# How four stages of an encoder layer meet, and two kinds of product issued twice in the attention

### What is the reference?

```python
def encoder_layer(x, c, ..., past):
    sh1, sc1, gt1, sh2, sc2, gt2, sh3, sc3, gt3 = jnp.split(silu(c) @ w_cond + b_cond, 9, axis=-1)
    x = post_norm(x, swiglu(modulate(x, sh1, sc1), ...), 1.0 + gt1, 0.5, ln1_g, ln1_b)
    h = modulate(x, sh2, sc2)
    rq, rk, rv, rg, aq, ak, av, iq, ik, iw = mixer_inputs(h, pos, w_in)
    o_ret = retention(...)                      # chunks of 64
    o_att = dsa_attend(aq, iq, iw, pos, k, v, ik, topk=256)
    x = post_norm(x, concat(o_ret, o_att) @ w_out, 1.0 + gt2, 1.0, ln2_g, ln2_b)
    x = post_norm(x, swiglu(modulate(x, sh3, sc3), ...), 1.0 + gt3, 0.5, ln3_g, ln3_b)

def dsa_attend(q, iq, iw, qpos, k, v, ik, topk):
    s = einsum('bqhd,bsd->bqhs', iq, ik) * 64 ** -0.5
    index_score = einsum('bqh,bqhs->bqs', iw, relu(s))      # then the chunk-causal limit
    _, idx = lax.top_k(index_score, topk)
    logits = einsum('bqhd,bqkhd->bqhk', q, k[idx]) * 64 ** -0.5
    return einsum('bqhk,bqkhd->bqhd', softmax(logits), v[idx])
```

### What was edited?

It has two parts.

How stages meet:
- The columns by which the second stage scales and shifts its input are computed in the first stage, and its first two tiles are loaded there, ahead of the last stores.
- In the third stage, keys and values are loaded as tiles come to need them: 2 tiles at the start, the others in pairs within the order of the work. Before, all 17 were issued first, and the queries of the index scores of the third tile and later ones stood behind them in the same queue.
- The last tile's norm of the third stage is no longer finished within it: its root, scaling and stores are issued at the start of the fourth stage, after that stage's first loads. The fourth stage takes its tiles in the order of `TILES`, and its small table of norm columns is loaded first and not after nine tiles. The norm's buffers are kept from the third stage to the fourth.

In the attention, each index score product of a prompt tile and each mask product is issued twice, one directly after the other, into the same place with `start=True`, so that the result is the same.

```diff
@@ ffn_stage, SyncE
             if which == 2:
+                e.dma_start(out=LC[:], in_=A["lnc2"]).then_inc(*hit(s + "_lc", 0, 16))
                 for t in range(9):
-                    e.dma_start(out=H[:, 13 + t, 0:1024], in_=x_bf[t * 128:(t + 1) * 128, :]).then_inc(...)
+                    e.dma_start(out=H[:, 13 + t, 0:1024], in_=rows_of(x_bf, tile[t])).then_inc(...)
+                c.tail_sp(e)
...
-            else:
-                e.dma_start(out=LC[:], in_=A["lnc2"]).then_inc(*hit(s + "_lc", 0, 16))
+            if which == 2:
+                e.wait_ge(*at("c_x", NT - 1))
...
                 if st[0] == "d":
                     t = st[1]
+                    if t == 12 and which == 1:
+                        for j in range(2):
+                            e.wait_ge(*at(s + "_ns%d" % j, j))
+                            normalised(c, e, j)
@@ ffn_stage, GpSimd and ScalarE
+            if which == 2:
+                c.tail_pool(e)
...
+            if which == 2:
+                c.tail_act(e)
@@ ffn_stage, VectorE
+                    if st[1] == 5:
+                        e.wait_ge(*own(s + "_mod"))
+                        e.wait_ge(*at("u_lc", 0))
+                        input_columns(e, c.XG[:], c.XH[:], c.LC, 3, s + "_modc")
@@ second_stage, SyncE
             load(e, 0)
-            for i, (dst, src) in enumerate(((LC, "lnc1"), (GC, "gc"), (CMASK, "cmask"), (ACOS, "acos"), (ASIN, "asin"))):
+            load(e, 1)
+            for i, (dst, src) in enumerate(((GC, "gc"), (CMASK, "cmask"), (ACOS, "acos"), (ASIN, "asin"))):
                 e.dma_start(out=dst[:], in_=A[src]).then_inc(*hit("b_cn", i, 16))
             for b in range(4):
                 e.dma_start(out=S0[b][:], in_=A["sret"][b].rearrange("h k v -> k h v")).then_inc(*hit("b_s0", b, 16))
-            load(e, 1)
@@ load(e, t)
-            e.dma_start(out=NBI[t % 2][:], in_=c.NS[t * 128:(t + 1) * 128, :]).then_inc(...)
+            if t >= 2:
+                normalised(c, e, t)
@@ second_stage, VectorE
-            e.wait_ge(*at("b_cn", 4))
-            ...
-            e.tensor_tensor(out=XH[:], in0=XH[:], in1=c.MODT[:, 24:32, :], op=ALU.add).then_inc(*hit("b_c0"))
-            e.wait_ge(*own("b_c0"))
@@ third_stage, SyncE
-            for t in range(NT):
-                e.dma_start(out=KT[:, t, :, :].rearrange("p a b -> p (a b)"), in_=c.ATS[t][:, 512:1024]).then_inc(...)
-                e.wait_ge(*at("c_one", 0))
-                e.dma_start(out=V[:, t, :, 0:64], in_=c.VTS[t].rearrange("p (h d) -> p h d", d=64)).then_inc(...)
-                if t == 3:
-                    gate_rows(c, e, GB, 0, "c_gb")
-                    ...
+            kv = [0]
+            keys(e, kv, 2)
+            gate_rows(c, e, GB, 0, "c_gb")
+            ...
             ikload(e, 0)
             ikload(e, 1)
             for st in order:
...
                     if r + 2 < NT:
                         iload(e, r + 2)
+                    keys(e, kv, (TILES[r] | 1) + 1 if st[1] < 16 else 16)
+                    if st[1] == 16:
+                        keys1(e, 16)
...
-            store(e, NT - 1)
+            c.tail_sp = lambda e: store(e, NT - 1)
+
+        def keys1(e, t):
+            e.dma_start(out=KT[:, t, :, :].rearrange("p a b -> p (a b)"), in_=c.ATS[t][:, 512:1024]).then_inc(...)
+            e.wait_ge(*at("c_one", 0))
+            e.dma_start(out=V[:, t, :, 0:64], in_=c.VTS[t].rearrange("p (h d) -> p h d", d=64)).then_inc(...)
@@ third_stage, TensorE
                         if t < 16:
-                            ins = e.matmul(bank[:, par, 0:n], lhsT=iq[rows, i, :],
-                                           rhs=IKT[rows, c0 // 128:(c0 + n) // 128, :].rearrange("p a b -> p (a b)"), start=True, stop=True)
+                            for again in range(2):
+                                ins = e.matmul(bank[:, par, 0:n], lhsT=iq[rows, i, :],
+                                               rhs=IKT[rows, c0 // 128:(c0 + n) // 128, :].rearrange("p a b -> p (a b)"), start=True, stop=True)
...
-                            e.matmul(bank[:, par, :], lhsT=mask, rhs=NB4[:].rearrange("p a b -> p (a b)"), start=True, stop=True)
+                            for again in range(2):
+                                e.matmul(bank[:, par, :], lhsT=mask, rhs=NB4[:].rearrange("p a b -> p (a b)"), start=True, stop=True)
@@ third_stage, ScalarE and GpSimd
-            normalise(e, NT - 1)
+            c.tail_act = lambda e: normalise(e, NT - 1)
...
+            c.tail_pool = last_tile
+
+        def last_tile(e):
+            constants(e, NT - 1)
             affine(e, NT - 1)
...
-        fence(c)
+        fence(c, keep=("c_res", "c_n1", "c_var", "c_root", "c_rs", "c_n", "c_nb", "c_p", "c_x", "c_ns0", "c_ns1", "c_xs0", "c_xs1"))
```

More of the change, by code:

```diff
@@ L199, with rows_of @@
 SUBS = [[(0, 512), (512, 512), (1024, 128)], [(0, 512), (512, 512)]]
+def rows_of(ap, t):
+    return ap[t * 128:(t + 1) * 128, :]
 def by_vector(t):
@@ L246, in ffn_items, with __init__ @@
     return items
+class Norm:
+    def __init__(self, c, es):
+        self.GB = c.sb(es, "GB", [128, 2, D])
+        self.LNG = c.sb(es, "LNG", [128, D])
+        self.LNB = c.sb(es, "LNB", [128, D])
+        self.T = [c.sb(es, "T%d" % i, [128, D]) for i in range(2)]
+        self.XR = [c.sb(es, "XR%d" % i, [128, D]) for i in range(2)]
+        self.XO = [c.sb(es, "XO%d" % i, [128, D]) for i in range(2)]
+        self.st = [c.sb(es, "st%d" % i, [128, 2, 6]) for i in range(2)]
+        self.mv = [c.sb(es, "mv%d" % i, [128, 4]) for i in range(2)]
 def gate_rows(c, e, GB, i, name):
@@ L261, in ffn_stage @@
     order = ffn_order(which)
+    tile = list(range(NT)) if which == 1 else TILES
     s = "u" if which == 1 else "w"
@@ L275, in ffn_stage @@
         S = [sb("S%d" % i, [128, 512]) for i in range(2)]
[L276 to L282, removed]
+        if which == 1:
+            NR = Norm(c, es)
+        else:
+            NR = c.NR
+        GB, LNG, LNB, T, XR, XO, st_, mv = NR.GB, NR.LNG, NR.LNB, NR.T, NR.XR, NR.XO, NR.st, NR.mv
+        NB = [sb("NB%d" % i, [128, D], BF16) for i in range(2 if which == 1 else 0)]
         XB = [sb("XB%d" % i, [128, D], BF16) for i in range(3)]
         XF = sb("XF", [128, 8, 128])
-        st_ = [sb("st%d" % i, [128, 2, 6]) for i in range(2)]
-        mv = [sb("mv%d" % i, [128, 4]) for i in range(2)]
         c5 = sb("c5", [128, 8, 5])
@@ L334, in sp @@
                     t = st[1]
+                    if t == 12 and which == 1:
+                        for j in range(2):
+                            e.wait_ge(*at(s + "_ns%d" % j, j))
+                            normalised(c, e, j)
+                    if t == 0 and which == 2:
+                        for j in range(2):
+                            e.wait_ge(*own("c_xs%d" % j))
+                        e.wait_ge(*at("c_res", NT - 1))
                     if t >= 2:
                         e.wait_ge(*at(s + "_res", t - 2))
-                    e.dma_start(out=XR[t % 2][:], in_=x_res[t * 128:(t + 1) * 128, :]).then_inc(*hit(s + "_xr%d" % (t % 2), t, 16))
+                    e.dma_start(out=XR[t % 2][:], in_=rows_of(x_res, tile[t])).then_inc(*hit(s + "_xr%d" % (t % 2), t, 16))
                     if t >= 1:
@@ L347, in store @@
             dst = c.XS if which == 1 else A["y"]
-            e.dma_start(out=dst[t * 128:(t + 1) * 128, :], in_=XO[t % 2][:]).then_inc(*hit(s + "_xs%d" % (t % 2), t, 16))
+            e.dma_start(out=rows_of(dst, tile[t]), in_=XO[t % 2][:]).then_inc(*hit(s + "_xs%d" % (t % 2), t, 16))
         def item(e, key):
@@ L358, in xload @@
             name = "sw_" + s + "xb%d" % t if t < 9 else "sw_" + s + "xc%d" % (t % 3)
-            e.dma_start(out=dst, in_=x_bf[t * 128:(t + 1) * 128, :]).then_inc(*hit(name, t, 16))
+            e.dma_start(out=dst, in_=rows_of(x_bf, tile[t])).then_inc(*hit(name, t, 16))
         def affine(e, i):
@@ L429, in act @@
                         if t == 1:
-                            e.wait_ge(*at(s + "_mod", 0))
+                            e.wait_ge(*at(s + "_mod", 0 if which == 1 else "xh"))
                         xfree(e, t)
@@ L491, in dve @@
                             e.wait_ge(*own(s + "_xmD"))
-                        e.tensor_tensor(out=by_sequence(XF[:], t), in0=by_sequence(TPB[ntr[t]], t), in1=columns(XG, t),
+                        e.tensor_tensor(out=by_sequence(XF[:], tile[t]), in0=by_sequence(TPB[ntr[t]], tile[t]), in1=columns(XG, tile[t]),
                                         op=ALU.mult).then_inc(*hit(s + "_xf"))
                         e.wait_ge(*own(s + "_xf"))
-                        e.tensor_tensor(out=by_sequence(xmT[:, :, l0:l0 + 128], t), in0=by_sequence(XF[:], t),
-                                        in1=columns(XH, t), op=ALU.add).then_inc(*hit(s + "_xmD", t))
+                        e.tensor_tensor(out=by_sequence(xmT[:, :, l0:l0 + 128], tile[t]), in0=by_sequence(XF[:], tile[t]),
```

(68 more changed lines are left out.)

47 lines of the change are left out of this document (17 added, 30 removed).

### What does the profiler show before the change?

The page is one execution under the profiler, slowest core; times in us unless marked ns, Lnnn a source line. Parts: engine busy times, 40 slices in busy tenths (PEclk is TensorE's granted clock), DMA queues, the critical chain, the costliest instruction groups (busy, mean ns, idle before and its releaser), DMA issues.

```text
span 2610.1 us, 41658 instructions; the slowest of 8 cores (2584.1 to 2610.1 us)
## 1 busy us (share of the span) xinstructions
PE 1999.1 (77%) x12864; PEld 996.8 (38%) x13091; DVE 994.0 (38%) x1856; ACT 928.2 (36%) x1571; POOL 903.0 (35%) x1498
## 2 busy tenths in 40 slices
PE   1999999874788888136777787878745199999997
PEld 1545444432344444002233334533322045544443
DVE  0212431122344444237666664155432132253224
ACT  1221421111244444136666664366543031141111
POOL 1001441124355566235543333134452201053015
PEclk9999999987899999556667666576656599999998
DMA  9577558774777785721011025701011547534402
GB/s 168 95 116 117 123 117 145 115 170 128 164 184 171 180 175 115 149 54 34 27 35 43 29 58 117 143 31 37 27 45 61 132 90 124 101 117 98 80 17 97
DMA packets 215076, 262.91 MB, mean 101 GB/s; under 512 B 119871, under 2 KB 148292, under 8 KB 213582
## 3 DMA queue, kind: packets, MB, share of 16 engines
q0 software_dynamic: 54896, 112.75, 27.9%
q1 hardware_dynamic: 159966, 147.48, 19.0%
HBM read 302.65 MB, written 76.56 MB: 145 GB/s over the span
## 4 chain that ended last, share of the span: by engine, by line
PE 51%; issue 11%; POOL 10%; DVE 9%; DMA 8%; ACT 6%; SPq 4%; DVEq 0%; POOLq 0%; ACTq 0%
PE p_pA L611 12%; PE p_pB L617 12%; PE p_pY L663 7%; PE p_Gb L878 6%; PE p_P L1583 3%; DMA s_XR<-xin 2%; PE p_P L1521 2%; DMA s_BIG<-w_condP 2%; PE p_P L1519 2%; POOL s_XO L370 1%; PE p_Yc L1459 1%; ACT s_E L1609 1%; ACT s_JA L1602 1%; POOL s_Tc L1801 1%; POOL s_T L368 1%
## 5 line engine op out<-in xcount | busy, mean ns | idle before, releaser
L611 PE MATMUL p_pA<-s_BIG 128*128 128x512 bf16 (+1 forms) x1710 | 360.2, 351 | 21.7 <-ACT s_S L457 7.5
L617 PE MATMUL p_pB<-s_BIG 128*128 128x512 bf16 (+1 forms) x1732 | 358.8, 348 | 1.5
L663 PE MATMUL p_pY<-s_WD,s_H 128*128 128x512 bf16 x1464 | 325.6, 381 | 19.8 <-DVE s_T L540 14.8
L526 DVE TENSOR_TENSOR s_H<-s_S,p_pB 128x512 bf16<-128x512 f32 (+1 forms) x220 | 133.4, 608 | 532.9 <-PE p_pB L617 523.0
L457 ACT ACTIVATE s_S<-p_pA 128x512 f32<-128x512 f32 (+1 forms) x220 | 117.2, 534 | 524.0 <-PE p_pA L611 524.0
L1679 DVE TENSOR_SCALAR_CACHE_REDUCE s_JD<-s_I,s_BS 128x256 bf16<-128x256 f32 (+14 forms) x270 | 235.9, 874 | 167.4 <-POOL s_BS L1773 157.9
L1602 ACT ACTIVATE s_JA<-s_I,s_BS 128x256 bf16<-128x256 f32 (+14 forms) x270 | 222.1, 822 | 160.4 <-POOL s_BS L1773 92.2
L1609 ACT ACTIVATE s_E<-p_P 128x1024 bf16<-128x1024 f32 x153 | 155.8, 1018 | 234.8 <-PE p_P L1521 161.9
L611 PEld LDWEIGHTS p_pA<-s_BIG 128*128 128x128 bf16 x1760 | 158.7, 99 | 184.9 <-issue 28.8
L617 PEld LDWEIGHTS p_pB<-s_BIG 128*128 128x128 bf16 x1760 | 160.1, 98 | 168.8 <-issue 4.9
L663 PEld LDWEIGHTS p_pY<-s_WD,s_H 128*128 128x128 bf16 x1496 | 145.7, 98 | 193.3 <-issue 23.2
(11 more groups left out here) (199 smaller groups left out, 2773.2 us busy)
## 6 DMA issues: line engine op xcount, KB each, us to landing
s_BIG<-f1gu POOLq DMA_DIRECT2D x44, 512.0 KB, 8.4
s_BIG<-f2gu POOLq DMA_DIRECT2D x44, 512.0 KB, 6.1
s_BIG<-w_condP POOLq DMA_DIRECT2D x36, 512.0 KB, 10.5
ct_scratch<-s_PO SPq DMA_DIRECT2D x40, 256.0 KB, 3.5
s_XR<-xin SPq DMA_DIRECT2D x17, 512.0 KB, 8.3
xs_scratch<-s_XO SPq DMA_DIRECT2D x17, 512.0 KB, 3.9
s_TAB<-k_rtab SPq DMA_DIRECT2D x17, 512.0 KB, 6.9
s_XRc<-xs_scratch SPq DMA_DIRECT2D x17, 512.0 KB, 4.0
```

Of the source, the lines that this page charges most:

```text
L526: e.tensor_tensor(out=H[:, st[2], s0:s0 + sn], in0=S[m % 2][:, 0:sn], in1=pB[m % 2][:, 0:sn], op=ALU.mult).then_inc(*hit(s + "_h", m))
L611: ins = e.matmul(pA[m % 2][:, 0:sn], lhsT=w[:, 0, kc, :], rhs=xmT[:, kc, s0:s0 + sn], start=(kc == 0), stop=(kc == 7))
L617: ins = e.matmul(pB[m % 2][:, 0:sn], lhsT=w[:, 1, kc, :], rhs=xmT[:, kc, s0:s0 + sn], start=(kc == 0), stop=(kc == 7))
L663: ins = e.matmul(pY[half][:, :], lhsT=H[:, f, l0:l0 + 128], rhs=WD[:, f, half * 512:(half + 1) * 512], start=(f == 0), stop=(f == NFC - 1))
```

### How long did it take before?

| | before |
|---|---|
| median of 3 executions | 2602.86 us (2597.04 to 2604.36) |
| the profiled execution, its own time | 2611.38 us |
| its span on the slowest core (core 2) | 2610.1 us |
| spans of the eight cores | 2584.1 to 2610.1 us |
| PE busy | 1999.1 us (77%), 12864 matmuls |
| DVE, ACT, POOL busy | 994.0, 928.2, 903.0 us |
| DMA packets | 262.91 MB |

### What happened to the run time?

The kernel now needs 1.3% less time.

The changed kernel takes 2566.63 us, median of 4 executions, against 2601.66 us; the ratio is 0.9868, 95% interval 0.9847 to 0.9889. So it is faster by about 35 us, a third of the 105 us that were forecast. All ratios here leave out executions in which one die ran disturbed at a lower clock; medians of all executions contain them.

The account below looks back on a forecast made before the run. TensorE was taken as idle at stage borders and as the busiest engine, at a low clock, in the attention; 85 us off at borders and 20 us for doubled products: 2603 - 85 - 20 = 2498 us, range 2410 to 2590.

Parts of the forecast that it names:

- the four terms of the sum: Savings forecast at three stage borders, 40, 30 and 15 us, and 20 us in the attention from products issued twice.
- The start of the projection: Second stage's start: TensorE waits 23.1 us for a tile whose columns come late; only 15 us counted off.
- the price of the late states: Second stage's start: recurrent states that GpSimd waits for land late too, so only 15 of 23.1 us were counted.
- The start of the attention: Third stage: TensorE waits 43.5 us for the third tile's index weights, queued behind 17 key and value loads; 40 us off.
- with two loaded first, they land early: Third stage: with two key and value tiles loaded first, the third tile's index weights land early; 40 us off.
- The start of the second feed-forward: Fourth stage's start: waits of 23.9 us for the first tile and 16.7 us for VectorE shrink; 30 us off.
- norm and columns leave that path: Fourth stage's start: the last norm and the columns no longer hold TensorE, but weights must still be fetched; 30 us off.
- The doubled products: Attention: 220 us more busy time at today's clock, but a clock of some 0.85 expected; 20 us off.
- the products that others wait for come sooner: Attention: at the higher clock TensorE is as busy as before and delivers awaited products sooner; 20 us off.
- the 26 us laid on the middle stretch: Attention: 26 us more on 82.09 busy of 100 makes 108 us at clock 0.66, taking 84 us at 0.85.
- The way to the other side: Attention: clock stays near 0.66, some 15% more for 900 us (135 us), about 2650 us; slower by over 0.3% 0.11.

### Why was the prediction right in its direction and wrong in its size?

The forecast was 2498 us (2410 to 2590); the kernel takes 2566.63 us, a ratio of 0.9868 (0.9847 to 0.9889) to 2601.66 us. The direction was right and the time is within the range, but of the 105 us forecast 35 came: each of the four terms of the sum was too large, and two of them came to nothing. That the time fell into the range all the same says little, as the range was 180 us wide.

**The main cause.** The whole gain comes from how the stages meet. With the joins alone, each product issued once, the ratio is 0.985 (0.9805 to 0.9895), the same within its interval as with both parts (0.9868); with the doubling alone it is 1.003 (1.0016 to 1.0043). On the slowest core's trace 22.6 us are gained where the attention begins and 19.4 us between the last attention tile's norm and the first product of the second feed-forward, of 44.5 us in all (single executions; the medians differ by 35 us). The parts of the joins were not run one by one, so how the gain divides among them is read from the traces.

**The start of the projection: forecast 15 us, got 1.7.** The step that failed was the price of the late states: they were named and taken as 8 of the 23 us, and they took back nearly all of it. The columns had been waited for 23.1 us, and the first product did start 23.4 us earlier (639.17 in place of 662.52 us). But 16.2 us of new waiting for GpSimd gave that back: its rotated queries stood behind four copies of the samples' recurrent states, which waited 33.86 us for loads and are needed only by the last tile. The forecast named these loads and still counted 15 us. With the copies moved to the fifth tile the ratio was 0.9806 (0.9785 to 0.9826), some 16 us less than with the change alone, and the wait for GpSimd was gone. The Trainium skill, "TensorE: Matmul & The Clock Gate", section "Architectural detail: the array is 16× 32×32, not 1× 128×128", says that TensorE's queue can pull weight loads ahead, while GpSimd's is strictly first in, first out on each of its cores. The trace agrees: the first rotated query began at 673.67 us, just as the four copies (2.29 us from 671.41 us on) ended.

**The start of the attention: forecast 40 us, got 22.6.** The step that failed was "with two loaded first, they land early". 15 loads for other purposes (gate rows, norm rows, the samples' index keys) stood still ahead of the third tile's index weights, and TensorE still waited 20.4 us for these weights, where it had waited 43.5. With those loads moved behind, the ratio stayed at 0.9863 (0.9839 to 0.9886): the wait for the third tile's weights fell to 8.9 us, but GpSimd then waited for the fourth tile's, and its part of the second tile's bisection stood behind that in its order until 1104.74 us, about as in the changed kernel (1103.26 us).

**The start of the second feed-forward: forecast 30 us, got 19.4.** The step that failed was "norm and columns leave that path": the columns left it, of the norm only a part did. The tile loads still could not start until 15.7 us after the last tile's norm began (20.4 us before the change). The timeline of all engines after the change at that place:

```profile
2013.94 1.23 DVE L1761 TENSOR_TENSOR s_T<-p_P,s_GB 128x1024 f32<-128x1024 f32 x1 [8.94 <-PE p_P L1628]
...
2020.51 0.26 POOL L1840 TENSOR_SCALAR s_mv<-s_mv 128x1 f32<-128x1 f32 x1 [0.17 <-POOL s_mv L1838]
2020.74 2.34 POOL L1852 TENSOR_TENSOR s_T<-s_T,s_LNG 128x1024 f32<-128x1024 f32 x1
...
2023.22 2.34 POOL L1854 TENSOR_TENSOR s_XO<-s_T,s_LNB 128x1024 f32<-128x1024 f32 x1
...
2025.63 0.32 SPq L1450 DMA_DIRECT2D x_scratch<-s_XO  x1
...
2029.61 6.84 SPq L332 DMA_DIRECT2D s_H<-n_scratch  x9
...
2041.85 1.01 PE L638 MATMUL p_tp<-s_identb,s_H 128*128 128x128 bf16 x8 [28.02 <-DMA s_H<-n_scratch]
...
2051.18 1.06 PE L653 MATMUL p_pA<-s_xmT,s_RING 128*128 128x512 bf16 x2 [4.32 <-ACT s_xmT L465]
```

Only the last tile's store was moved behind the tile loads. The store of the tile before it still stands ahead of the fence in SyncE's order, and GpSimd scales and shifts that tile only after it has had the last tile's root (2020.51 us), so the store goes out at 2025.63 and the nine tile loads from 2029.61 us on. So the last norm's root is still on the path. The tiles then land slowly: TensorE gets its first one at 2041.85 us, 12.2 us after the loads began, where it took 3.5 us before the change (2058.57 to 2062.03 us). What is new is that the first weights are issued ahead of the tiles, from 2016.40 us on, where they followed them before (2059.15 us); the transfer engines are full (share 1.04 from 2030 to 2051 us). That the store holds the loads and that the weights slow them is read from the order of the code and the traces; neither was run apart.

**The doubled products: forecast 20 us gained, got nothing.** With the doubling alone the kernel was 8 us slower. The clock did what was forecast in kind: in the attention it rose from 0.64 to 0.79, where 0.85 had been assumed, so that TensorE was about as busy as before (660 us in place of 645 of 913). The copies were priced too high: 220 us at the clock of before, where they added 102 us of work at full clock, 157 us at 0.65 (and the 26 us laid on the middle stretch stood on no row; 220 us spread over the 913 us are 24 in each 100). What failed was the further step, "the products that others wait for come sooner", taken as 20 us. The higher clock was spent on the copies. In the attention, the products that weren't doubled did get shorter (the logit products 121.8 us with both parts against 144.1 us with the joins alone, the weighted score sums 103.0 against 127.1 us), and the doubled ones longer in sum (masks 183.9 against 127.0 us, index scores 118.3 against 93.3 us): 46 us given back in these two groups and 82 us added. The logits stand behind their doubled mask, and ScalarE waited no less for them (172.7 us with both parts, 161.5 us with the joins alone). From the first tile's norm to the last one's it comes to 820.8 us with the copies and 818.2 us with the joins alone. With each product issued four times the kernel took 2616.68 us, 50 us more than with each issued twice: TensorE had come to 0.99 of full clock and 93 to 95% busy in two stretches of 150 us of the attention, and nothing more could be paid in that way there. What a higher clock would be worth here without the copies isn't shown, as no run has the one without the other.

**The way to the other side**, a clock that stays near 0.66, didn't come about.

### What carries over to other kernels?

A wait that is taken away at a border is worth only the distance to the next wait in the same queues: ask, for every engine and for the queue that issues the loads, what stands ahead of the next thing in its order, and move what only the last tile needs.

Here copies of products raised TensorE's clock by about the work that they added, so the sum was zero to within the intervals, and with each product issued four times, where the clock reached its upper level in parts of the attention, the kernel took 50 us more than with each issued twice. Before copying a product for the sake of the clock, ask which wait on the path is made of products that are not copied, and whether these stand behind the copies.

### What did the runs show of the hardware?

The granted clock in this attention followed the amount of matmul work: 0.65, 0.79 and 0.89 with each mask and index score product issued once, twice and four times, for 418, 521 and 704 us of work at full clock (busy time by clock), in stretches of 912, 913 and 960 us. From once to twice TensorE's busy time (642, 660 us; 657, 670 us on core 3 of the same executions, whose matmul records are whole) hardly moved. The Trainium skill, "TensorE: Matmul & The Clock Gate", section "What's actually happening", has it that the default state is throttled and activity releases the throttle; these runs agree in so far as the granted clock rose with the work. What they add is that in this kernel the clock and the added work balanced: the doubling alone made the kernel 0.3% slower (ratio 1.003, 1.0016 to 1.0043).
